# Normalising the softmax over three attention groups before the weights are turned back, with two projection blocks moved ahead

**Profile.** One profiled execution on the slowest core, in us unless ns is written; L12 is line 12 of the kernel. 1 busy time (PEld: TensorE's weight loads), 2 busy tenths in 40 slices (PEclk: granted clock), 3 DMA queues, 4 the chain that ended last, 5 costly groups with the idle time before them and its releaser, 6 DMA issues.

```text
span 1869.0 us, 26736 instructions
## 1 busy us (share of the span) xinstructions
PE 1853.6 (99%) x9522; PEld 1575.9 (84%) x9522; DVE 1123.7 (60%) x1654; ACT 954.3 (51%) x1831; POOL 1037.0 (55%) x1225
## 2 busy tenths in 40 slices
PE   8999999999999999999999999999999999999998
PEld 7899888888888988888889888888878789998887
DVE  5766664274223487888647854867546748754642
ACT  5546663473424455545455642376646746653332
POOL 5845553443255697888656733355624364565572
PEclk9999999999999999999999999999999999999999
DMA  6598871542133423333143321679412344732231
GB/s 225 168 236 228 254 192 46 185 144 66 51 133 126 147 90 113 106 120 107 53 134 85 102 73 46 153 205 256 125 41 66 102 145 122 197 102 91 91 119 51
DMA packets 125067, 238.13 MB, mean 127 GB/s; under 512 B 12780, under 2 KB 18520, under 8 KB 124430
## 3 DMA queue, kind: packets, MB, share of 16 engines
q1 hardware_dynamic: 101140, 184.05, 30.8%
q0 software_dynamic: 12672, 23.07, 7.5%
q10 hardware_dynamic: 11130, 29.37, 4.3%
HBM read 220.97 MB, written 15.46 MB: 127 GB/s over the span
## 4 chain that ended last, share of the span: by engine, by line
PE 95%; DVE 3%; ACT 1%; DMA 0%; issue 0%; SPq 0%; POOL 0%; DVEq 0%; ACTq 0%
PE proj L2824 18%; PE proj L2826 18%; PE proj L2825 18%; PE proj L2983 3%; PE proj L2984 3%; PE proj L2982 3%; PE work L3288 2%; PE work L3289 2%; PE work L3287 2%; PE proj L2976 2%; PE proj L2979 2%; PE proj L2978 2%; PE work L2983 1%; PE work L2984 1%; PE work L2982 1%; PE work L2824 1%
## 5 line engine op out<-in xcount | busy, mean ns | idle before, releaser
L819 POOL TENSOR_TENSOR w_lo<-w_raw,w_hi 128x256 fp32r<-128x256 f32 x888 | 749.3, 879 | 604.0 <-ACT w_hi L896 603.7
L896 ACT CAST w_hi<-w_raw 128x512 fp32r<-128x512 f32 x532 | 314.9, 619 | 272.8 <-PE proj L2826 153.6
L2824 PE MATMUL proj<-act_hi,w_hi 128*128 128x512 f32 (+1 forms) x1056 | 398.6, 377 | 0.6 <-DVE arena L2173 0.3
L2826 PE MATMUL proj<-act_hi,w_lo 128*128 128x512 f32 (+1 forms) x1056 | 390.9, 370 | 0.0
L2825 PE MATMUL proj<-act_lo,w_hi 128*128 128x512 f32 (+1 forms) x1056 | 390.8, 370 | 0.0
L896 ACT CAST w_hi<-arena 128x512 fp32r<-128x512 f32 x274 | 168.0, 623 | 189.6 <-PE proj L2826 95.7
L819 POOL TENSOR_TENSOR w_lo<-arena,w_hi 128x256 fp32r<-128x256 f32 x228 | 205.1, 933 | 66.6 <-ACT w_hi L896 66.4
L2824 PEld LDWEIGHTS proj<-act_hi,w_hi 128*128 128x128 f32 x1056 | 199.1, 188 | 35.5 <-issue 0.7
L2826 PEld LDWEIGHTS proj<-act_hi,w_lo 128*128 128x128 f32 x1056 | 199.0, 188 | 34.3
L2825 PEld LDWEIGHTS proj<-act_lo,w_hi 128*128 128x128 f32 x1056 | 199.1, 189 | 33.7 <-issue 0.7
L1906 DVE TENSOR_TENSOR w_lo<-arena,w_hi 128x512 fp32r<-128x512 f32 x132 | 101.2, 778 | 77.8 <-ACT w_hi L896 77.6
(11 more groups left out here) (481 smaller groups left out, 3956.7 us busy)
## 6 DMA issues: line engine op xcount, KB each, us to landing
w_raw<-in_w_in SPq DMA_DIRECT2D x134, 256.0 KB, 3.3
w_raw<-in_w_in_ab SPq DMA_DIRECT2D x130, 256.0 KB, 2.7
w_raw<-in_w_mlp SPq DMA_DIRECT2D x72, 256.0 KB, 2.9
arena<-in_w_mlp SPq DMA_DIRECT2D x28, 512.0 KB, 3.7
w_raw<-in_w_in_c SPq DMA_DIRECT2D x56, 256.0 KB, 2.8
arena<-in_w_in SPq DMA_DIRECT2D x40, 256.0 KB, 4.6
arena<-in_w_in_ab SPq DMA_DIRECT2D x32, 256.0 KB, 4.5
w_raw<-in_w_out_ab SPq DMA_DIRECT2D x32, 256.0 KB, 2.6
```

The lines of the kernel that those rows point to most:

```text
L819: ins = pool.tensor_tensor(w_lo[:, slot, c], raw_of(b)[:, c], w_hi[:, slot, c].bitcast(F32), ALU.subtract)
L896: act.copy(w_hi[:, b % RING, :], raw_of(b)).then_inc(hi_ready, 1)
L2824: pe.matmul(out_, a_hi, b_hi, start=first, stop=False, skip_group_check=by_part)
L2826: return pe.matmul(out_, a_lo, b_hi, start=False, stop=last, skip_group_check=by_part)
```

**Timings so far.**

| | before |
|---|---|
| median of 3 runs | 1871.39 us (1870.76 to 1871.74) |
| the profiled execution's own time | 1870.76 us |
| its span | 1869.0 us |
| PE busy | 1853.6 us, 99% |
| DVE, ACT, POOL busy | 60%, 51%, 55% |
| PE's share of the chain that ended last | 95% |
| granted PE clock, 340 to 500 us | 1.00 |
| PE busy, 430 to 440 us | 8.77 of 10 us; 10 of 10 in the stretches on both sides |
| the two reads of `qk_made` (L1213) | 2048 KB each, median 13.7 us from issue to landing |
| the reads of `bias_diag` (L1210) | 512 KB: 4.7 us; two of 256 KB: median 6.6 us |

**Computes.**

```python
for g, (win, dil) in enumerate(ATT_GROUPS):
    o_g, lse_g = dilated_attention(hatt[:, :, g, 0], hatt[:, :, g, 1], hatt[:, :, g, 2],
                                   _group_bias(rel_bias, g, dil), dil, win // dil)
    outs.append(o_g)
    lses.append(lse_g)
wts = jax.nn.softmax(jnp.stack(lses, axis=0), axis=0)
o_att = jnp.sum(wts[..., None] * jnp.stack(outs, axis=0), axis=0).reshape(B, S, ATT_W)
y_att = o_att.astype(x.dtype) @ w_o_attn[i]
g_gla, g_att = jnp.split(hgate, 2, axis=-1)
mix = (jax.nn.sigmoid(g_gla) * y_gla + jax.nn.sigmoid(g_att) * y_att) @ w_out[i]
```

**Modification.** In the rows of 4 x 512, DVE now also takes the reciprocal of the sum of the three weights and multiplies the weights with it, before they are turned back. With that the eight transposes of the sum, and on the turned columns the reciprocal and two multiplies, are left out. Two more gate blocks stand before the weights are turned back (at the tenth block and not the eighth), twelve instead of ten run beside the softmax, and four instead of six behind the last head. ACT empties the second gate slab before the first head, and prepares weight blocks in other portions. The two reads of `qk_made` are issued ahead of the three bias reads.

```diff
--- before.py
+++ after.py
@@ -672,8 +672,8 @@
         gla_beside = [[(last_q, j) for j in js] for js in ((2, 3), (4, 5), (6,), (7,))]
 
         gate_blocks = [(s, j) for s in by_name["mix_gate"] for j in range(s.n)]
-        logits_beside, softmax_beside = (gate_blocks[0:2], gate_blocks[2:4]), gate_blocks[4:14]
-        probs_beside, after_probs = gate_blocks[14:26], gate_blocks[26:32]
+        logits_beside, softmax_beside = (gate_blocks[0:2], gate_blocks[2:4]), gate_blocks[4:16]
+        probs_beside, after_probs = gate_blocks[16:28], gate_blocks[28:32]
 
         DOWN_S = {D_T1: 0, D_T3: 1, D_T2: 2, D22: 3}
 
@@ -1206,11 +1206,11 @@
                     ahead(last_q)
                 output_copied(m)
             act.wait_ge(gla_o_copied, 2 * MT)
+            for g in range(2):
+                act.dma_start(att_qk_back[g], qk_dram[g]).then_inc(dram_returned, 16)
             for g in range(3):
                 act.dma_start(bias[g], bass.AP(diag_dram[g], P - 1, [[DIAG[g] - 1, P], [P * DIAG[g], 4], [1, KEYS[g]]]))\
                    .then_inc(bias_loaded, 16)
-            for g in range(2):
-                act.dma_start(att_qk_back[g], qk_dram[g]).then_inc(dram_returned, 16)
             head_roots(lambda r: gla_o[:, r // GLA_HEADS, (r % GLA_HEADS) * GLA_DV:(r % GLA_HEADS + 1) * GLA_DV], head_squares_gla)
             act.preload_act_table_set("natural_log_exp_and_others")
 
@@ -1252,7 +1252,8 @@
             act.wait_ge(lse_ready, 2)
             act.activation(lse_rows[0:4], lse_rows[0:4], ACT.Exp).then_inc(log_ready, 1)
             act.preload_act_table_set("sigmoid_and_others")
-            prepare(mg2.first + 4)
+            prepare(mg2.first + 3)
+            mix_gate_out(mg1, gla_gate_mix[:, 4:8, :])
             for h in range(ATT_HEADS):
                 act.wait_ge(pt_full, 3 * h + 1)
                 if h:
@@ -1260,18 +1261,14 @@
                 act.copy(att_pt[0][:, 0:512], work[:, 0, :]).then_inc(pt_copied[0], 1)
                 act.copy(att_pt[0][:, 512:7 * P], work[:, 1, 0:3 * P]).then_inc(pt_copied[0], 1)
                 if h == 0:
-                    prepare(mg2.first + 6)
-                    mix_gate_out(mg1, gla_gate_mix[:, 4:8, :])
                     prepare(mg2.first + KD)
-                elif h == 1:
                     act.wait_ge(proj_free, mg0.end)
                     for c in range(4):
                         step(act.activation(gla_gate_mix[:, c, :], gla_gate_mix[:, c, :], ACT.Sigmoid))
-                    prepare(mg3.first + 2)
+                elif h == 1:
+                    prepare(mg3.first + 3)
                 elif h == 2:
                     prepare(mg3.first + 5)
-                else:
-                    prepare(mg3.first + 6)
                     mix_gate_out(mg2, mix[:, 0:4, :])
                     prepare(mg3.first + KD)
             act.wait_ge(gla_gated, 2 * MT)
@@ -2142,14 +2139,13 @@
                .then_inc(lse_ready, 1)
             vec.wait_ge(log_ready, 2)
             step(vec.tensor_tensor(top_, lse_rows[0:4, 0, :], lse_rows[0:4, 1, :], ALU.add))
-            vec.tensor_tensor(top_, top_, lse_rows[0:4, 2, :], ALU.add).then_inc(lse_ready, 1)
+            step(vec.tensor_tensor(top_, top_, lse_rows[0:4, 2, :], ALU.add))
+            step(vec.reciprocal(top_, top_))
+            vec.tensor_tensor(lse_rows[0:4], lse_rows[0:4], top_.unsqueeze(1).to_broadcast([4, 3, SEQ]), ALU.mult)\
+               .then_inc(lse_ready, 1)
             step(vec.reciprocal(att_coef[:], att_sum[:]))
             vec.wait_ge(lse_full, 4)
             step(vec.tensor_tensor(att_coef[:], att_coef[:], work[:, 3, 0:48], ALU.mult))
-            step(vec.reciprocal(att_tmp[:, 0:32], work[:, 3, 48:80]))
-            vec.tensor_tensor(att_coef[:, 0:16], att_coef[:, 0:16], att_tmp[:, 0:16], ALU.mult)
-            strided = att_coef[:, 16:48].rearrange("p (g c) -> p g c", g=2)
-            step(vec.tensor_tensor(strided, strided, att_tmp[:, 16:32].unsqueeze(1).to_broadcast([P, 2, 16]), ALU.mult))
             for h in range(ATT_HEADS):
                 for g in range(3):
                     for z in range(4):
@@ -3193,16 +3189,12 @@
                         c = (g * 4 + z) * 4
                         t = natural(z) if g == 0 else by_stride(z)
                         ins = pe.transpose(work[:, 3, c:c + 4], lse_rows[0:4, g, t], ident[0:4, 0:4])
-                for at, tokens in enumerate((natural, by_stride)):
-                    for z in range(4):
-                        c = 48 + (at * 4 + z) * 4
-                        ins = pe.transpose(work[:, 3, c:c + 4], lse_max[0:4, tokens(z)], ident[0:4, 0:4])
                 ins.then_inc(lse_full, 1)
 
             for at, (s, j) in enumerate(softmax_beside):
                 if at == 4:
                     lse_turned()
-                elif at == 8:
+                elif at == 10:
                     lse_back()
                 gate_block(s, j)
             pe.wait_ge(dram_returned, 16 * 5)
```

**Outcome.** The kernel now needs 0.52% more time.

| | before | after |
|---|---|---|
| median | 1870.76 us (1869.64 to 1871.74) | 1880.97 us (1880.04 to 1881.36) |
| ratio | | 1.0052, 95% interval 1.0039 to 1.0066 |
| span of the profiled execution | 1869.0 us | 1877.9 us |
| PE busy | 1853.6 us | 1857.4 us |

What follows compares the result with a forecast made beforehand. TensorE, busy 99% of the span, was taken to bound the kernel. From 1871.4 us, 0.8 for dropped transposes and 1.2 for a removed wait gave 1869.4 us, between 1868.0 and 1870.8.

Steps and rivals of the forecast that it cites:

- the swap of the big reads and the bias reads: Ahead of the logits: reordered transfers share one queue; both sets should land by 367 us, ahead of logits at 370.15.
- a bias that lands too late: Before the biased logits: bias lands at 376 us, TensorE waits about 5 us, total 1874.4 to 1876 us; slower given 0.04.
- The transposes: On TensorE: dropping eight transposes of the sums of weights saves some 0.8 us of its order.
- The new work on the rows: On VectorE before weights are turned back: reciprocal of 4x512 at 2.5 us, multiply of 4x1536 at 1.75 us.
- The 3 us to spare: VectorE's reciprocal and multiply end near 420 us, the transposes of the weights start near 423.0.
- The wait that should have gone: TensorE's 1.23 us wait for the first turned probabilities' copy goes: copy at 438.1 us, needed at 438.7.
- the forecast gain: Whole kernel: 0.8 us from fewer transposes and 1.2 us from the removed wait, 0.11% less time.

**Why the prediction was wrong.**

The prediction was 1869.4 us, 0.11% less than before, and no difference that counts; the kernel took 1880.97 us against 1870.76 us before, 10.2 us more (ratio 1.0052, 1.0039 to 1.0066).

**The main cause is the order in which ScalarE issues its reads.** With the two reads of 2 MB issued first, the three issues of the small bias reads took 9.03 us in place of 1.50 us. ScalarE does nothing else while it stands there, so it cast the next weight blocks later (at 367.36 in place of 361.74 us, in an execution that had been 1.18 us ahead: 6.8 us in all), GpSimd made their low parts later, and TensorE stood still for 6.25 us and then worked for some 3.1 us at 1.2 in place of 2.4 GHz. Together 8 us. The order alone, put into the kernel before, took it to 1878.8 us (ratio 1.0044); the changed kernel with the order undone took 1872.04 us (1.0005); with the transfers in the slow order but the bias issued after ScalarE's squares and root, 1872.33 us (1.0009). The last one separates the issue from the transfers: what costs is the engine that stands at the issue, not the bias that lands late (VectorE had it some 2 us before it had logits to add it to) or the weight loads beside it.

**The step that failed: the issues were taken as free.** The prediction treated the swap of the big reads and the bias reads as a matter of when data lands: both sets by 367 us, and as the worst case a bias that lands too late. The bias was there in time, at 366.6 us at the latest with the logits at 376.96 us, and VectorE never held TensorE up for it. What was left out is that an issue is an instruction of ScalarE's own order, that the trace before showed ScalarE held for 3.1 us by "issue" with the five reads in the good order, and that the casts for TensorE come behind it. A delay of 6.8 us of the casts became 6.25 us of TensorE's waiting, so TensorE's stock of prepared blocks had covered only about 0.6 us. The Trainium skill, on the page "DMA: Bandwidth & Descriptors", section "Issuing engines are not separate DMA queues", calls the time to initiate a DMA "usually small relative to the DMA itself". Here the trace disagrees: the third bias issue alone stood 7.06 us for a transfer of 256 KB, when such a transfer had landed a median of 6.6 us after its issue in the kernel before.

**The transposes: right.** Eight transposes fewer were forecast at 0.8 us and gave 0.73 us of TensorE's order.

**The new work on the rows: right in effect, too small in size.** The reciprocal of 4x512 was put at 2.5 us and took 3.34 us; the multiply was put at 1.75 us and took 2.30 us. The 3 us to spare were 1.7 us, and TensorE did not wait for them. Scaling from 32 to 48 elements up to 512 was a long way to stretch two rows.

**The wait that should have gone: wrong.** TensorE was to find the copy of the first turned probabilities ready, with 0.6 us to spare, on the assumption that the scaling takes 12.8 us as before. It took 15.55 us, and the wait grew from 1.23 to 2.16 us, with 1.67 us of half clock behind it in the profiled execution. The cause is the other part of the change: ScalarE now casts five weight blocks in one go in the first head's turn, so GpSimd makes ten halves of low parts in a row, and 7.85 us of that lies on the scaling, against 3.44 us before. Where GpSimd was still VectorE did 11 scalings in 2 us, beside it 4. The Trainium skill, on the page "SBUF — State Buffer", section "SBUF: two separate sides", says that VectorE's two-port operations and GpSimd share one pair of ports under an exclusive lock, so that one blocks the other for a whole instruction. By that rule the two should slow each other if the scaling is such an operation, which no row here tells, and the trace agrees: GpSimd's operations in that stretch took 0.85 us each (8.45 us for ten), against 0.70 us (8.37 us for twelve) beside little work of VectorE in the run that is told next. In the kernel before, VectorE did 3 scalings in 2 us beside GpSimd and 10 in the next 2 us, when GpSimd had stopped. With only two of the five blocks cast in that turn, and the order of the issues undone, the scaling took 12.79 us, the wait was gone, and the kernel took 1868.23 us (ratio 0.9986, 0.9977 to 0.9995).

**So the forecast gain is real, and was covered twice.** The 2.0 us that were forecast for fewer transposes and no wait are there, at 2.4 us (0.9 to 4.3 by the interval of the ratio), once both collisions are out of the way. The change as made has them under 8 us of standing and half clock at the issue, and 3.8 us at the scaling (2.16 us of wait and 1.67 us of half clock). The gain of 2.0 and these two losses make 9.8 us more, where 10.2 us were measured.

**Left open.** What fills up when the bias reads stand behind the big ones (bytes, or the number of pieces) was not measured. Nor is it known why the clock fell behind the 2.16 us wait in the profiled execution of the changed kernel and not in that of the kernel with the order undone, which had the same wait, nor in how many executions it falls there.

**What to carry to other kernels.**

When transfers are reordered on an engine that also computes, read its "idle <- issue" rows and ask what work of that engine comes next and who waits for it, not only when the data lands. Large reads first can make the small issues behind them stand for microseconds; issue them last, or put the small ones behind the work that others wait for. And when casts or copies are regrouped, look at what their follower on GpSimd will run beside: here five blocks in one go made VectorE's operations 2.8 us longer in all.

**What the runs showed of the hardware.**

- Three issues of 512, 256 and 256 KB on ScalarE's queue took 1.50 us when they went first, 9.03 us right behind two issues of 2 MB, and 2.02 us some 8 us later. Of the 9.03 us the three took 0.46, 1.46 and 7.06 us.
- The granted clock fell to 0.50 during a wait of 6.25 us and came back after 3.1 us of work; in the run with only the order changed, a wait of 6.10 us was followed by a longer stretch at 0.50, from 370 to about 376 us. So nearly the same wait cost differently in two executions. Behind waits of 2.16 us it fell (to 0.50 from 449 to 451 us) in one execution and stayed at 1.00 in two others.
- Of VectorE's scalings (128 x 128 and 128 x 256 mixed) 10 or 11 fitted into 2 us while GpSimd stood, and 3 or 4 beside GpSimd's subtractions of 128 x 256. Transfers of 197 GB/s beside them left 10.
